# The gated delta rule as two interleaved streams, with the q and k norms as factors per token

**Trace summary.** The page is one execution under the profiler, slowest core; times in us unless marked ns, Lnnn a source line. Parts: engine busy times, 40 slices in busy tenths (PEclk is TensorE's granted clock), DMA queues, the critical chain, the costliest instruction groups (busy, mean ns, idle before and its releaser), DMA issues.

```text
span 2476.0 us, 21872 instructions
## 1 busy us (share of the span) xinstructions
PE 2152.8 (87%) x8556; PEld 1222.5 (49%) x8556; DVE 1011.9 (41%) x1719; ACT 301.0 (12%) x563; POOL 213.5 (9%) x267
## 2 busy tenths in 40 slices
PE   6999999998999999879978877877985888885776
PEld 3434344444478458736436777876742333332322
DVE  3579670114312300248563666666523233221114
ACT  3000000002100110031132111211120000000001
POOL 0343420000000000000000000000002111110111
PEclk9999999999999999989989889989897999998998
DMA  6111112123443451201105995000227999998996
GB/s 214 62 59 68 68 45 101 59 102 129 161 136 136 166 173 69 69 19 65 71 0 217 408 409 223 1 1 1 111 96 244 381 352 382 383 376 302 386 391 223
DMA packets 179104, 424.58 MB, mean 171 GB/s; under 512 B 9192, under 2 KB 25853, under 8 KB 178877
## 3 DMA queue, kind: packets, MB, share of 16 engines
q1 hardware_dynamic: 165536, 395.17, 43.4%
q0 software_dynamic: 8480, 22.95, 2.7%
q10 hardware_dynamic: 4989, 5.10, 0.6%
HBM read 334.79 MB, written 88.41 MB: 171 GB/s over the span
## 4 chain that ended last, share of the span: by engine, by line
PE 81%; DVE 7%; issue 5%; DMA 3%; ACT 2%; ACTq 0%; POOL 0%; DVEq 0%; SPq 0%; POOLq 0%
PE pb L435 48%; PE pb L1264 11%; PE pb L651 9%; PE pb L1278 5%; PE pb L638 3%; DMA arena<-in_w_gate_dram 2%; PE pb L1736 1%; PE pb L1748 1%; DVE arena L948 1%; PE pb L1258 1%; DVE arena L1053 1%; PE pb L419 1%; PE pb L662 1%; ACT arena L426 0%; DMA ldt<-in_log_dt_dram 0%
## 5 line engine op out<-in xcount | busy, mean ns | idle before, releaser
L435 PE MATMUL pb<-arena 128*128 128x512 f32 (+1 forms) x3264 | 1165.9, 519 | 9.2 <-DVE arena L2110 3.1
L435 PEld LDWEIGHTS pb<-arena 128*128 128x128 f32 x3264 | 618.8, 190 | 550.2 <-issue 507.8
L1264 PE MATMUL pb<-arena 128*64 128x512 f32 x1216 | 294.0, 638 | 66.5 <-issue 59.8
L651 PE MATMUL pb<-arena 128*128 128x128 f32 x1920 | 244.8, 284 | 4.7 <-DVE arena L1053 0.7
L651 PEld LDWEIGHTS pb<-arena 128*128 128x128 f32 x1920 | 230.5, 197 | 18.8 <-DVE arena L1053 10.8
L1264 PEld LDWEIGHTS pb<-arena 128*64 128x64 f32 x1216 | 107.9, 147 | 246.5 <-issue 246.5
L1391 DVE TENSOR_TENSOR arena<-pb,sm 128x512 f32<-128x512 f32 x38 | 26.3, 692 | 325.8 <-PE pb L1258 325.8
L1278 PE MATMUL pb<-arena 128*64 128x512 f32 x608 | 138.9, 597 | 19.8 <-issue 18.7
L1192 POOL DMA_INDIRECT expert_rows<-arena,idx x8 | 8.1, 1009 | 1519.7 <-DVE idx L1538 1517.6
L1053 DVE TENSOR_TENSOR arena<-arena,pb 128x512 f32<-128x512 f32 x120 | 82.4, 687 | 106.1 <-PE pb L651 105.1
L2156 DVE TENSOR_TENSOR arena<-pb,arena 128x256 f32<-128x256 f32 x32 | 13.6, 425 | 256.3 <-PE pb L435 256.3
(11 more groups left out here) (391 smaller groups left out, 1513.9 us busy)
## 6 DMA issues: line engine op xcount, KB each, us to landing
expert_rows<-arena SPq DMA_DIRECT2D x6, 12288.0 KB, 74.6
arena<-in_w_gate_dram SPq DMA_DIRECT2D x32, 2048.0 KB, 20.2
arena<-in_w_up_dram SPq DMA_DIRECT2D x32, 2048.0 KB, 19.1
arena<-in_w_down_dram SPq DMA_DIRECT2D x32, 2048.0 KB, 21.2
arena<-in_w_in_dram SPq DMA_DIRECT2D x16, 2048.0 KB, 8.0
arena<-in_w_ff_dram SPq DMA_DIRECT2D x16, 2048.0 KB, 8.9
arena<-in_w_mod_dram SPq DMA_DIRECT2D x12, 2048.0 KB, 13.1
arena<-in_w_out_dram SPq DMA_DIRECT2D x4, 2048.0 KB, 7.9
```

What stands on the lines that cost most here:

```text
L435: l = nc.tensor.matmul(o, lhs[i], rhs[i], start=(i == 0), stop=(i == n - 1))
L651: l = nc.tensor.matmul(PB[b][:, 256 * u + P * h:256 * u + P * h + P], lhs(f, h), rhs(f, h), start=True, stop=True)
L1264: l = nc.tensor.matmul(PB[2 + s][64 * h:64 * h + 64, :].rearrange("p (g n) -> p g n", g=2), XG[s][:, k % 4, 64 * (k // 4):64 * (k // 4) + 64],
```

**Timings so far.**

| | before |
|---|---|
| median of three runs | 2478.15 us (2477.35 to 2479.18) |
| the profiled execution | 2477.54 us, span 2476.0 us |
| TensorE busy | 2152.8 us (87%) |
| VectorE busy | 1011.9 us (41%) |
| ScalarE busy | 301.0 us (12%) |
| Pool busy | 213.5 us (9%) |
| mean granted TensorE clock | 0.941 |

**Reference program.**

```python
def l2norm(a):
    af = a.astype(jnp.float32)
    return af * lax.rsqrt(jnp.sum(af * af, axis=-1, keepdims=True) + EPS)
...
    q = l2norm(q.reshape(b, t, DN_HEADS, DK))
    k = l2norm(k.reshape(b, t, DN_HEADS, DK))
...
    m = jnp.where(idx[:, None] > idx[None, :],
                  jnp.einsum('bhnid,bhnjd->bhnij', k_beta, k) * decay, 0.0)
    eye = jnp.eye(CHUNK, dtype=jnp.float32)
    a_mat = eye + m
    t_inv = lax.linalg.triangular_solve(a_mat, jnp.broadcast_to(eye, a_mat.shape), left_side=True,
                                        lower=True, unit_diagonal=True)
    u = t_inv @ (v * beta[..., None])
    w = t_inv @ (k_beta * jnp.exp(gc)[..., None])
    intra = jnp.einsum('bhnid,bhnjd->bhnij', q, k) * decay

    def step(s, blk):
        q_i, k_i, u_i, w_i, a_i, g_i = blk
        v_new = u_i - w_i @ s
        o_i = (q_i * jnp.exp(g_i)[..., None]) @ s + a_i @ v_new
        g_last = g_i[..., -1:]
        s = s * jnp.exp(g_last)[..., None] + jnp.einsum(
            'bhcd,bhce->bhde', k_i * jnp.exp(g_last - g_i)[..., None], v_new)
        return s, o_i
...
    o_f, s_f = gated_delta_chunked(q, k, v, g[:, :, 0], beta[:, :, 0], s0_fwd)
    o_b, s_b = gated_delta_chunked(flip(q), flip(k), flip(v), flip(g[:, :, 1]), flip(beta[:, :, 1]), s0_bwd)
    return o_f + flip(o_b), s_f, s_b
```

**Patch.** The twelve batches become six pairs: the forward and the backward chunk of one step are two streams whose inverses run interleaved on TensorE, and the state part of a pair (products with the state, new values, state, output) is issued between the steps of the next pair's inverse. A seventh round holds the last state part. The doublings keep only the products that are still used, and the inverse is turned once before the merges. The products of keys with keys and with queries are made once per chunk, and they and the turned k and v tiles fill places in the first two rounds. Pool builds the decay matrices, M, their masked parts and the first factor of the inverse for the next pair; the rows of decay sums go through DRAM once and are loaded back broadcast to all partitions. VectorE keeps the reads of products. The q and k tiles are no longer normalised: the sums of squares are taken as one column per token, k's norm goes into beta and into v's scale, and q's norm into the epsilon of the output norm. The loads of the last two weight units come after the last inverse, and the zeroing of the expert rows starts before the Fourier products.

The core of the diff follows; of the removed lines, which the section on the kernel before shows, none is repeated.

```diff
+CHUNKS = ((4, 5, 0, 1, 2, 3), (5, 4, 3, 2, 1, 0))
+NPAIR = 6
+FILL = {(0, 0): (("ktok", 4), ("vtok", 4)), (0, 1): (("ktok", 5), ("vtok", 5)), (0, 2): (("kk", 0), ("kq", 0)),
+        (0, 3): (("kk", 3),), (0, 4): (("kq", 3),), (0, 5): (("ktok", 0),), (0, 6): (("vtok", 0), ("ktok", 3)),
+        (0, 7): (("vtok", 3), ("ktok", 1)), (0, 8): (("vtok", 1), ("ktok", 2), ("vtok", 2)),
+        (1, 3): (("kk", 1), ("kq", 1)), (1, 6): (("kk", 2), ("kq", 2))}
+
...
+                if name == "iz":
+                    pe_delta_first(pe)
...
+        def pe_delta_first(pe):
+            pe.wait_ge(sem("gdiff"), 1)
+            nc.tensor.transpose(PB[4][0:48, 0:P], gk[:, GCUM].rearrange("p d c h -> p (d c h)"), ident).then_inc(
+                sem("delta_product"), 1)
+            pe.wait_ge(sem("sq_ready"), 12)
+            for c in range(6):
+                for h in range(H):
+                    sq = sqk[:, h, c * P:(c + 1) * P] if c < 4 else sqc[:, h, (c - 4) * P:(c - 3) * P]
+                    nc.tensor.matmul(PB[5][:, 4 * c + h:4 * c + h + 1], sq, ones[:, 0:1], start=True, stop=True)
+            for c in range(4):
+                for h in range(H):
+                    n = 24 + 4 * c + h
+                    l = nc.tensor.matmul(PB[5][:, n:n + 1], sqq[:, h, c * P:(c + 1) * P], ones[:, 0:1], start=True, stop=True)
+            l.then_inc(sem("delta_product"), 1)
+            for c in (4, 5):
+                heads_product(S_BANK["kk", c], keys(c), keys(c)).then_inc(sem("delta_product"), 1)
...
+                def turn_mu(s):
+                    pe.wait_ge(sem("delta_prep"), N_POOL["MU", s, j])
+                    heads_turn(PB[3 * s], m(stream[s][S_MU])).then_inc(sem("delta_product"), 1)
+
+                def square2(s):
+                    nu, nl = m(stream[s][S_NU]), m(stream[s][S_NL])
+                    pe.wait_ge(sem("delta_update"), N_DVE["NL", s, j])
+                    pe.wait_ge(sem("delta_prep"), N_POOL["NU", s, j])
+                    heads_product(PB[3 * s + 1], nu, nl).then_inc(sem("delta_product"), 1)
+                    heads_product(PB[3 * s + 2], nl, nu).then_inc(sem("delta_product"), 1)
...
+                def apply8(s):
+                    pe.wait_ge(sem("delta_evac"), N_ACT["S8L", s, j])
+                    pe.wait_ge(sem("delta_update"), N_DVE["P2", s, j])
+                    heads_product(PB[3 * s + 2], m(stream[s][S_2L]), m(UI[s][j % 2])).then_inc(sem("delta_product"), 1)
+
+                def turn_inverse(s):
+                    pe.wait_ge(sem("delta_update"), N_DVE["P3", s, j])
+                    heads_turn(PB[3 * s], m(UI[s][j % 2])).then_inc(sem("delta_product"), 1)
+
+                def cross(s, r):
+                    pe.wait_ge(sem("delta_prep"), N_POOL[f"MS{r}", s, j])
                     if r:
+                        pe.wait_ge(sem("delta_update"), N_DVE[f"T{r - 1}", s, j])
+                    else:
+                        pe.wait_ge(sem("delta_evac"), N_ACT["T", s, j])
+                    heads_product(PB[3 * s + 1], m(stream[s][S_MS + r]), m(stream[s][S_NL])).then_inc(sem("delta_product"), 1)
+
+                def merge(s, r):
+                    x, u = m(stream[s][S_2U]), m(UI[s][j % 2])
+                    pe.wait_ge(sem("delta_evac"), N_ACT[f"X{r}", s, j])
+                    if r:
+                        pe.wait_ge(sem("delta_update"), N_DVE[f"U{r - 1}", s, j])
                     if r < 2:
...
+                        heads_product(PB[3 * s], u, x).then_inc(sem("delta_product"), 1)
+                    heads_product(PB[3 * s + 2], x, u).then_inc(sem("delta_product"), 1)
+
+                pe_fill(pe, j, 0)
+                if inv:
+                    turn_mu(0)
+                    turn_mu(1)
+                pe_fill(pe, j, 1)
+                if old:
+                    old_state(0)
+                if inv:
+                    square2(0)
+                    square2(1)
+                pe_fill(pe, j, 2)
+                if old:
+                    old_state(1)
+                if inv:
+                    square4(0)
+                    square4(1)
+                pe_fill(pe, j, 3)
+                if inv:
+                    square8(0)
+                    square8(1)
+                    apply8(0)
+                    apply8(1)
+                pe_fill(pe, j, 4)
+                if old:
+                    new_values(0)
+                if inv:
+                    turn_inverse(0)
+                    turn_inverse(1)
+                pe_fill(pe, j, 5)
+                if old:
+                    new_values(1)
+                if inv:
+                    cross(0, 0)
+                    cross(1, 0)
+                pe_fill(pe, j, 6)
+                if inv:
+                    merge(0, 0)
+                    merge(1, 0)
+                    cross(0, 1)
+                    cross(1, 1)
+                pe_fill(pe, j, 7)
+                if old and inv:
+                    into_state(0)
+                    into_state(1)
+                if inv:
+                    merge(0, 1)
+                    merge(1, 1)
+                    cross(0, 2)
+                    cross(1, 2)
+                pe_fill(pe, j, 8)
+                if lat:
+                    outputs(0)
+                    outputs(1)
+                if inv:
+                    merge(0, 2)
+                    merge(1, 2)
...
+            for src, dst, n0 in ((kcT, sqc, 4), (kT, sqk, 0)):
+                for i in range(H):
+                    act.wait_ge(sem("qkv_ready"), n0 + i + 1)
+                    nc.scalar.activation(dst[:, i], src[:, i], ACT.Square).then_inc(sem("sq_ready"), 1)
             nc.scalar.activation(gk[:, EG], gk[:, GCUM], ACT.Exp).then_inc(sem("gexp"), 1)
             nc.scalar.activation(gk[:, KDEC], gk[:, 12], ACT.Exp).then_inc(sem("gexp"), 1)
             nc.scalar.activation(gk[:, ETOT], gk[:, ETOT], ACT.Exp).then_inc(sem("gexp"), 1)
+            act.wait_ge(sem("qkv_ready"), 20)
+            for i in range(H):
+                nc.scalar.activation(sqq[:, i], qT[:, i], ACT.Square).then_inc(sem("sq_ready"), 1)
...
+        def act_row(act, s, i):
+
+            c = CHUNKS[s][i]
+            if i:
+                act.wait_ge(sem("delta_prep"), N_POOL["MU", s, i - 1])
+            r = 24 * s + 4 * c
+            act.dma_start(E[s], decay[r:r + 4].rearrange("(o h) p -> o (h p)", o=1).to_broadcast([P, 4 * P])).then_inc(
+                sem(f"row_loaded{s}"), 16)
+
+        def act_decay(act, s, i):
+
+            act.wait_ge(sem("delta_prep"), N_POOL["D", s, i])
+            nc.scalar.activation(E[s], E[s], ACT.Relu, scale=-1.0).then_inc(sem("delta_evac"), 1)
+            act.wait_ge(sem("delta_evac"), N_ACT["relu", s, i])
+            nc.scalar.activation(E[s], E[s], ACT.Exp, scale=-1.0).then_inc(sem("delta_evac"), 1)
+
+        def act_delta_first(act):
+            act.wait_ge(sem("delta_product"), N_PE["decay"])
+            nc.scalar.activation(grow, PB[4][0:48, 0:P], ACT.Copy).then_inc(sem("delta_evac"), 1)
+            act.wait_ge(sem("delta_evac"), N_ACT["decay"])
+            act.dma_start(decay, grow).then_inc(sem("decay_stored"), 16)
+            for c in (4, 5):
+                act.wait_ge(sem("delta_product"), N_PE["kk", c])
+                nc.scalar.activation(kkt[c], S_BANK["kk", c][:], ACT.Copy).then_inc(sem("delta_evac"), 1)
+            act.wait_ge(sem("delta_update"), N_DVE["sums"])
+            nc.scalar.activation(kroot, ksum[:, 0:24], ACT.Sqrt, scale=0.25).then_inc(sem("delta_evac"), 1)
+            act.wait_ge(sem("decay_stored"), 16)
+            for s in range(2):
+                act_row(act, s, 0)
...
+            dve_delta_first(dve, do)
+            dve_delta(dve)
...
+            STT(osq[:, 0:16], osq[:, 32:48], 1.0 / P, qeps, ALU.mult, ALU.add).then_inc(sem("o_sum"), 1)
...
+        def dve_delta_first(dve, do):
+            V = nc.vector
+            dve.wait_ge(sem("delta_product"), N_PE["norms"])
+            V.tensor_scalar(ksum, PB[5][:, 0:40], 4 * EPS, None, ALU.add).then_inc(sem("delta_update"), 1)
+            dve.wait_ge(sem("delta_update"), N_DVE["sums"])
+            do(V.reciprocal(kinv, ksum[:, 0:24]))
+            do(V.tensor_scalar(qeps, ksum[:, 24:40], EPS * P, None, ALU.mult))
+            beta = gk[:, BETA].rearrange("p d c h -> p d (c h)")
+            V.tensor_tensor(beta, beta, kinv.unsqueeze(1).to_broadcast([P, 2, 24]), ALU.mult).then_inc(sem("delta_update"), 1)
+            V.memset(zero, 0.0).then_inc(sem("zero_ready"), 1)
...
+                def residual(s):
+                    product("ks", s, i)
+                    ps, c = V4(S_BANK["ks", s, i][:]), CHUNKS[s][i]
+                    for h in range(H):
+                        ins = STT(V4(R_[s])[:, h], ps[:, h], one(NEG, s, h), vtok[:, c, h], ALU.mult, ALU.add)
+                    ins.then_inc(sem("delta_update"), 1)
...
+                def state(s):
+                    product("su", s, i)
+                    ps = V4(S_BANK["su", s, i][:])
```

(262 more changed lines are left out.)

382 lines of the change are left out of this document (199 added, 183 removed).

**Predicted.** It took a serial chain through TensorE and VectorE, batch after batch, as the bound. Norms 32 us less and delta stage 113 us less, with some 3 us given back, made about 142 us less: 2336 us, between 2305 and 2375.

**Outcome.** Change in run time: -8.5%.

| | before | after |
|---|---|---|
| median | 2478.3 us (4 runs) | 2268.45 us (4 runs, 2267.29 to 2269.03) |
| ratio to before, 95% interval | | 0.9153 [0.914, 0.9165] |
| span of the profiled execution | 2476.0 us | 2266.2 us |
| first batch or pair begins, last one ends | 1333.67, 1764.4 us | 1308.39, 1553.6 us |
| TensorE, VectorE, ScalarE, Pool busy | 2152.8, 1011.9, 301.0, 213.5 us | 2039.8, 822.0, 298.2, 363.4 us |

The kernel is 210 us faster, 68 us more than forecast. The two spans differ by 209.8 us, and that divides without a remainder: the delta stage (all batches or pairs) begins 25.3 us earlier and lasts 245.2 instead of 430.7 us, 185.5 us less; what lies behind it lasts 712.6 instead of 711.6 us.

The account below looks back on a forecast made before the run.

Parts of the forecast that it names:

- the forecast's sum for the delta stage: Delta stage: 276 to 295 us of passes, 25 for uncovered evacuations, 8 for last state part; about 318 in place of 431.
- The norms taken off the path: Between the projections' end at 1253 us and the first inverse: 49 us in place of 81, so 32 us less.
- the one-column sums: Between 1253 us and the first inverse: 80 one-column passes at 0.125 us each, 10 us.
- the key products behind them: First key products, before the first inverse: 2 us.
- The count: Delta stage: 1152 products of 128x128, turns of k and v included, so 2304 passes.
- The price of a pass: Delta stage on TensorE: 0.12 to 0.128 us a pass, giving 276 to 295 us.
- The waits: Delta stage: 25 us where the other stream leaves an evacuation uncovered, and 8 us for the last state part.
- The late weight loads: Weight units loaded late: may give back some 3 us.
- Pool as the limit, the way to a slower kernel: Delta stage: at 3.6 us per Pool operation, six pairs last 475 us, kernel about 2490 us; slower had 0.05.

**Why the kernel gained 210 us where 142 were forecast.**

The main cause is that TensorE no longer stands still or runs slowly in the delta stage (all batches or pairs of the delta rule): 78 us of waits fell to 1 us up to the last state part, the granted clock rose from 0.91 to 1.00, and the stage went from 430.7 to 245.2 us. A pass is here one matmul record on TensorE: a 128x128 product stands as two, a turn (a transpose) as one. By an estimate from busy times and counts, the 185 us are three parts. In the stage before, TensorE was not busy for 81 us, and the chain after has 9.8 us on other engines: 71 us less. The stage has 496 passes fewer, at 0.110 us some 55 us. And a pass costs on average 0.110 us instead of about 349.5/2640 = 0.132, some 59 us. The forecast named the first part and the direction of the whole, and sized the stage's gain at 113 us.

The step that failed is the forecast's sum for the delta stage: 2304 passes at 0.12 to 0.128 us and 33 us of waits, 318 us.

- **The norms taken off the path: right in kind, 25 us in place of the 32 forecast.** The kernel before with this part alone was 21.8 us faster. Too small were the one-column sums and what stands by them. The sums were priced at 0.125 us a pass from one-column products elsewhere, 10 us, and took 14.4 us; the key products behind them took 3.6 us in place of 2, and the projection behind those 28.4 instead of 27.5 us. The granted clock fell in the sums: 0.69 over the first 7 us and then 0.50, which is the 1.2 GHz level; the last 32 of these passes took 6.83 us, 0.213 each.
- **The delta stage: forecast 318 us, measured 245.2 us.** Three terms were too large.
  - *The count.* 2304 passes were counted, with turns at two passes. The trace has one record for a turn, and the 16 passes of the first key products were counted in two places: 2144 passes, 160 fewer, some 18 us.
  - *The price of a pass.* 0.12 to 0.128 us was called the price of a dense pass, but it was busy time over count in the kernel before. That average held slow passes at half clock after each of VectorE's 5 us of building, in all twelve batches, and the open ends of groups that an engine waited for. Dense passes at full clock cost 0.110 us. This was some 32 us, the largest error. The trace before had the right price, and one record a turn, in the 48 turns of k and v, issued without a gap: 0.109 us each.
  - *The waits.* 25 us were allowed for evacuations (copies of a product out of its bank by VectorE or ScalarE) left open and 8 us for the last state part. Up to the last state part TensorE waited 1.0 us, and in that part the chain lay 9 us on other engines: 23 us too many, all from the evacuations.
- **The late weight loads: forecast 3 us, nothing seen of it.** From the end of the stage to the end of the kernel it took 712.6 us, before 711.6; no run undid this part alone.
- **Pool as the limit, the way to a slower kernel: did not come.** Pool was busy for 128 of 246 us, at 1.04 to 1.27 us an operation, and in the stage TensorE waited for it not once. The Trainium skill says in "GPSIMD Engine Reference", section 3, that Pool takes about twice VectorE's time for an addition of two tensors. The trace roughly agrees: 1.27 us beside VectorE's 0.69 us on the same 128x512, 1.8 times.

The line of the 48 turns in the chain of the kernel before (start us, us, what):

```profile
1324.60 5.25 PE pb L563 x48
```

What three of the parts are worth was measured by undoing each alone. With the two streams run one after the other, the stage took 69 us more; with Pool held back to the end of each round, 55 us more; with the state part in its own round, 9 us more. The fourth, the work itself, is an estimate: 2144 passes where the kernel before had 2544 and 24 products 512 columns wide, which by their time count as four passes each, so 496 passes less; adding 288 passes to the changed kernel cost 0.111 us each, so that is 55 us. The four make 188 us beside the 185.5 measured. Parts undone singly need not add up, and no run undid two together, so that they nearly do can be chance. Undone singly, interleaving, matrices made ahead and fewer products are worth 55 to 69 us each, and the late state part adds little beside two streams. No run made the matrices ahead on VectorE, so what the move to Pool gives by itself is not shown.

Most of the lost clock goes with the long waits for the matrices. With Pool held back TensorE idled for 44 us in the stage, nearly all in ten waits of up to 5.1 us, and the clock fell to 0.50 in each of five rounds, to 0.92 over the stage. With the streams one after the other it idled for about as long, 46 us, but in waits of mostly 0.6 to 0.9 us, and the clock stayed at 1.00 for five rounds and fell to 0.50 once, for 10 us in the last, to 0.98 over the stage. So short waits did not always leave the clock up; its fall cost some 4 us in that kernel, and some 2 us in each of the five rounds with long waits. The kernel before shows a long wait and the slow start behind it at the start of its second batch, where VectorE builds the matrices (window us, length, PE, PEld, DVE, ACT, POOL busy, granted clock, DMA share, GB/s):

```profile
1368.00:1370.00 2.00, 0.00 (x0) 0.00 (x0) 1.80 (x4) 0.63 (x1) 0.00 (x0) 0.95 1.02 412
1370.00:1372.00 2.00, 0.13 (x1) 0.13 (x2) 1.90 (x4) 0.00 (x0) 0.00 (x0) 0.50 1.02 412
1372.00:1374.00 2.00, 2.00 (x10) 2.00 (x11) 2.00 (x7) 0.00 (x0) 0.00 (x0) 0.50 1.02 412
1374.00:1376.00 2.00, 2.00 (x12) 2.00 (x11) 1.82 (x4) 0.00 (x0) 0.00 (x0) 0.50 1.02 410
1376.00:1378.00 2.00, 2.00 (x17) 2.00 (x17) 0.00 (x0) 1.09 (x2) 0.00 (x0) 0.84 1.02 410
1378.00:1380.00 2.00, 2.00 (x21) 2.00 (x20) 0.69 (x1) 0.70 (x2) 0.00 (x0) 1.00 1.02 412
```

TensorE counts as fully busy from 1372 us, yet it gets 10 to 12 passes through in 2 us instead of 21 until 1376. All twelve batches have such a stretch at 0.50. The Trainium skill, in "TensorE: Matmul & The Clock Gate", part 1, describes two levels, with the lower one as the state of rest that activity releases. The 0.50 and 1.00 of these rows agree.

**What to carry to other kernels.**

Price a pass from a dense stretch at full granted clock, not from busy time over count in a stage that waits; and count passes as the trace records them. If the change makes the stage dense, its time is passes times that price; here the 25 us allowed for open evacuations met 1.0 us of waits. Two independent chains interleaved on one engine covered evacuations of 0.6 to 0.7 us almost whole: a group of eight passes of one chain takes 0.88 us, longer than the evacuation of the other. Of the waits to remove, the long ones come first: here every pair of 4 to 5 us also cost a slow start behind it.

**What the runs showed of the hardware that was not expected.**

- The granted clock fell to 0.50 during 80 products of one column issued back to back, although TensorE counts as busy throughout: 1232 to 1240 us has 8.00 of 8.00 us busy at 0.50. The 64 passes of 512 columns behind them began slow and took 28.4 us instead of 27.5.
- How long the same 80 one-column passes take varies between kernels with nearly the same work ahead: 14.4 us in the changed kernel, 12.1 us in the kernel before with the norms alone, 12.4 us with the streams one after the other.
- TensorE held 1.00 from the start of the stage to its last state part, 232 us with 1.0 us of waits. With the streams one after the other, and waits of 0.6 to 0.9 us, it held it for five rounds and fell to 0.50 from 1594 to 1604 us in the sixth.
- The small loads of decay rows took 1.4 to 10.5 us to land, median 7.7, most of them beside the zeroing at 410 GB/s. They were issued a pair ahead, and TensorE waited behind none; with the streams one after the other it waited once for 2.6 us, on a copy of ScalarE that stood behind ScalarE's steps on the second pair's rows.
